# Decoder trunk on one core: a transposed residual, RMS factors applied to results, and the FFN in two passes

**Profile.** How to read it: one execution, slowest core, us unless ns; L and a number is a source line. 1 busy time by engine, 2 the same in 40 slices (tenths; PEclk the granted TensorE clock), 3 DMA queues, 4 the chain that set the end, 5 groups by cost and what they waited for, 6 DMA issues and landing times.

```text
span 1075.4 us, 17437 instructions
## 1 busy us (share of the span) xinstructions
PE 1028.6 (96%) x7220; PEld 957.5 (89%) x7223; DVE 577.1 (54%) x605; ACT 477.2 (44%) x575; POOL 29.9 (3%) x43
## 2 busy tenths in 40 slices
PE   5999999899998999999899999998999889999997
PEld 4999999799997999999799999996998779999996
DVE  4445454685485445454645454547556654454544
ACT  4434344574364444344534444344535544343442
POOL 2000000000000000000000000003001000000000
PEclk9999999999999999999999999999999989999999
DMA  9474554564335464654554655645552443746551
GB/s 321 161 233 151 200 189 162 173 200 157 118 119 194 140 233 154 197 190 161 172 186 144 221 169 182 200 152 177 157 158 79 136 144 132 230 143 211 178 173 39
DMA packets 137145, 183.79 MB, mean 171 GB/s; under 512 B 3028, under 2 KB 122008, under 8 KB 136984
## 3 DMA queue, kind: packets, MB, share of 16 engines
q1 hardware_dynamic: 135792, 179.51, 50.6%
q10 hardware_dynamic: 1224, 3.75, 1.0%
q0 software_dynamic: 96, 0.03, 0.0%
HBM read 182.24 MB, written 1.05 MB: 170 GB/s over the span
## 4 chain that ended last, share of the span: by engine, by line
PE 90%; DVE 5%; ACT 2%; POOL 1%; issue 1%; DMA 1%; DVEq 0%; POOLq 0%; SPq 0%; ACTq 0%
PE ch L915 20%; PE ch L917 20%; PE ch L916 20%; PE acc L915 9%; PE acc L916 9%; PE acc L917 9%; DVE w_lo L588 1%; DVE x_lo L617 1%; ACT w_hi L376 1%; DVE xn L609 1%; DMA xs<-in_x 1%; POOL act L345 1%; PE ch L957 1%; ACT xn L393 1%; PE acc L1046 1%
## 5 line engine op out<-in xcount | busy, mean ns | idle before, releaser
L915 PE MATMUL ch<-x_hi,w_hi 128*128 128x256 f32 x1760 | 502.1, 285 | 4.8 <-DVE x_lo L617 3.3
L916 PE MATMUL ch<-x_lo,w_hi 128*128 128x256 f32 x1760 | 499.3, 284 | 0.0
L917 PE MATMUL ch<-x_hi,w_lo 128*128 128x256 f32 x1760 | 499.3, 284 | 0.0
L588 DVE TENSOR_TENSOR w_lo<-raw,w_hi 128x2048 fp32r<-128x2048 f32 x163 | 374.6, 2322 | 141.0 <-ACT w_hi L376 140.7
L376 ACT ACTIVATE w_hi<-raw 128x2048 fp32r<-128x2048 f32 x168 | 320.3, 1908 | 131.7 <-PE acc L917 131.7
L915 PEld LDWEIGHTS ch<-x_hi,w_hi 128*128 128x128 f32 x1760 | 339.3, 193 | 10.0 <-DVE x_lo L617 3.6
L916 PEld LDWEIGHTS ch<-x_lo,w_hi 128*128 128x128 f32 x1760 | 339.2, 193 | 2.0 <-issue 0.2
L917 PEld LDWEIGHTS ch<-x_hi,w_lo 128*128 128x128 f32 x1760 | 339.0, 193 | 0.0
L643 DVE TENSOR_TENSOR act<-ch,mix 128x256 f32<-128x256 f32 x88 | 37.4, 425 | 268.9 <-PE ch L917 268.9
L915 PE MATMUL acc<-w_hi,y_hi 128*128 128x512 f32 x416 | 163.4, 393 | 0.4
L916 PE MATMUL acc<-w_lo,y_hi 128*128 128x512 f32 x416 | 162.7, 391 | 0.0
(11 more groups left out here) (167 smaller groups left out, 491.4 us busy)
## 6 DMA issues: line engine op xcount, KB each, us to landing
raw<-in_ffn_w_in SPq DMA_DIRECT2D x88, 1024.0 KB, 5.4
raw<-in_ffn_w_out SPq DMA_DIRECT2D x44, 1024.0 KB, 4.9
raw<-in_ab_w_in SPq DMA_DIRECT2D x14, 1024.0 KB, 5.0
raw<-in_cd_w_in SPq DMA_DIRECT2D x14, 1024.0 KB, 5.4
raw<-in_ab_w_out SPq DMA_DIRECT2D x4, 1024.0 KB, 4.8
raw<-in_cd_w_out SPq DMA_DIRECT2D x4, 1024.0 KB, 5.0
gains<-in_ffn_norm ACTq DMA_DIRECT2D x4, 512.0 KB, 3.7
cst<-in_consts SPq DMA_DIRECT2D x1, 1216.0 KB, 13.2
```

The costliest lines, as they stand in the source:

```text
L588: v.tensor_tensor(w_lo[:, pos, :], raw[:, pos, :], w_hi[:, pos, :].bitcast(F32), ALU.subtract).then_inc(lo_done, 1)
L915: pe.matmul(dst, l_hi, r_hi, start=start, stop=False, skip_group_check=True)
L916: pe.matmul(dst, l_hi, r_lo, start=False, stop=False, skip_group_check=True)
L917: return pe.matmul(dst, l_lo, r_hi, start=False, stop=stop, skip_group_check=True)
```

**Starting point.**

| quantity | value |
|---|---|
| median of three runs | 1082.59 us |
| span of the profiled execution | 1075.4 us |
| mean granted TensorE clock | 0.991 |
| busy: PE, DVE, ACT | 1028.6, 577.1, 477.2 us |
| chain that ended last: PE, DVE, ACT, POOL | 90%, 5%, 2%, 1% |

**Computes.**

```python
def rms_norm(x, gain):
    return x * lax.rsqrt(jnp.mean(x * x, axis=-1, keepdims=True) + 1e-6) * gain

def swiglu(x, w_in, w_out):
    gate, up = jnp.split(x @ w_in, 2, axis=-1)
    return (jax.nn.silu(gate) * up) @ w_out

for layer in range(2):
    x = x + 0.5 * swiglu(rms_norm(x, ffn_norm[layer, 0]), ffn_w_in[layer, 0], ffn_w_out[layer, 0])
    h = rms_norm(x, mix_norm[layer])
    x = x + (mixer_ab(h, ...) if layer % 2 == 0 else mixer_cd(h, ...))
    x = x + 0.5 * swiglu(rms_norm(x, ffn_norm[layer, 1]), ffn_w_in[layer, 1], ffn_w_out[layer, 1])
return rms_norm(x, final_norm)

def mixer_ab(h, w_in, w_out, ...):     # w_in 1024 x 3584, w_out 1024 x 1024
    q, f_pre, i_in, g, sc_b, sc_c, sc_u = jnp.split(h @ w_in, 7, axis=-1)
    ...                                # a gated linear recurrence | a gated short convolution
def mixer_cd(h, w_in, w_out, ...):     # the same sizes, and 8 columns of gates
    ...                                # a matrix memory with a max-stabiliser | causal attention
```

**Change tried.** The residual is kept transposed (`xT`, channels on the partitions). The input of a product is split without the RMS factor, with the gain only; sums of squares run over `ssq` on VectorE, one matmul with ones makes the mean per token, and the factor is multiplied onto the results when they leave PSUM (`rb`; `rcol` where tokens are on the partitions). The FFN keeps all 22 hidden blocks and multiplies by `w_out` in a second pass of four quarters, each three slots of 8, 8 and 6 blocks and 256 output columns. All products have 256 token columns with the weight stationary, apart from the three value projections, which now have 512 columns. The zero matmuls, the six rounds of transposes and the tile `acc` of the FFN are gone, and the order of the mixers' slots and steps is another.

```diff
-        xs = sb("xs", [P, T, D])
-        xn = sb("xn", [P, T, D])
+        xT = sb("xT", [P, KD, S])
+        x_hl = sb("x_hl", [P, KD, 2, S], F32R)
...
+PARTS = [(0, 8), (8, 16), (16, 22)]
...
+            def round_slot(n):
+                ae.wait_ge(slot_in[n % RING], 16 * (n // RING + 1))
+                if n >= RING:
+                    ae.wait_ge(*used_up[n - RING])
+                ae.activation(w_hi[:, n % RING, 0:width(n)], raw[:, n % RING, 0:width(n)], ACT.Copy).then_inc(hi_done, 1)
+
+            def next_input(m, d):
+                ae.wait_ge(x_new, 8 * (m - 1) + d + 1)
+                if m < 6:
+                    ae.activation(x_hl[:, d, 0, :], xT[:, d, :], ACT.Copy, scale=norm_gain(m, d)).then_inc(xh_ready, 1)
+                squares(m, d)
...
 # VectorE
+            def ffn(p):
+                for i in range(ITER):
+                    a = banks(g + 2 * i)
+                    if i == 0:
+                        token_rows(p)
+                    v.wait_ge(chunk, 2 * (g + 2 * i) + 2)
+                    own(v.tensor_tensor(tt[:, :, :], ch[:, a:a + 2, 0:S], both(rb[:, :]), ALU.mult))
+                    v.sem_inc(ch_free[(g + 2 * i) % 2], 2)
+                    v.sem_inc(g_ready, 1)
+                    rest(n + 2 * i + 3)
...
+                for q in range(4):
+                    last = n + 2 * ITER + 3 * q + 2
+                    rest(last + 1)
+                    rest(last + 2)
+                    gq = g + 2 * ITER + q
+                    for j in range(2):
+                        d = 2 * q + j
+                        v.wait_ge(chunk, 2 * gq + j + 1)
+                        own(v.tensor_tensor(tt[:, j, :], ch[:, banks(gq) + j, 0:S], rb[:, :], ALU.mult))
+                        v.sem_inc(ch_free[gq % 2], 1)
+                        own(v.tensor_tensor(xT[:, d, :], xT[:, d, :], tt[:, j, :], ALU.add))
+                        v.sem_inc(x_new, 1)
+                    if q < 3:
+                        rest(last + 3)
+                    new_input(p + 1, q)
+                    if q == 3:
+                        end_of_phase(p, last + 3)
+
+            def new_input(m, q):
+                for d in (2 * q, 2 * q + 1):
+                    if m < 6:
+                        low_input(m, d, xT[:, d, :])
+                    add_square(m, d)
...
 # TensorE
-            def part(pos, t, half, r, k, start, stop):
-                c, w = slice(t * P, (t + 1) * P), slice(512 * half, 512 * half + 512)
-                return three(acc[:, 2 * t + half, :], y_hi[:, k, c], y_lo[:, k, c], slot2(w_hi, pos)[:, r, w], slot2(w_lo, pos)[:, r, w], start, stop)
+            def three(bank, n, k, j, rhs, start, stop):
+                dst = ch[:, bank, 0:S]
+                pe.matmul(dst, w_at(w_hi, n, k, j), rhs[:, 0, :], start=start, stop=False, skip_group_check=True)
+                pe.matmul(dst, w_at(w_hi, n, k, j), rhs[:, 1, :], start=False, stop=False, skip_group_check=True)
+                return pe.matmul(dst, w_at(w_lo, n, k, j), rhs[:, 0, :], start=False, stop=stop, skip_group_check=True)
+
+            def in_slot(g, n, m, form, between=None, first=False):
+                pe.wait_ge(lo_done, n + 1)
+                open_banks(g)
+                if first:
+                    for k in range(KD):
+                        pe.wait_ge(xl_ready, 8 * m + k + 1)
+                        if k == 6 and between is not None:
+                            between()
+                        for j in range(2):
+                            ins = form(banks(g) + j, n, k, j, x_hl[:, k, :, :], k == 0, k == KD - 1)
+                            if k == KD - 1:
+                                ins.then_inc(chunk, 1)
...
+                for q in range(4):
+                    gq = g + 2 * ITER + q
+                    open_banks(gq)
+                    for part, (k0, k1) in enumerate(PARTS):
+                        ns = n + 2 * ITER + 3 * q + part
+                        pe.wait_ge(lo_done, ns + 1)
+                        for j in range(2):
+                            for k in range(k0, k1):
+                                if q == 0 and j == 0 and k % 2 == 0:
+                                    pe.wait_ge(y_ready, fi + k // 2 + 1)
+                                ins = three(banks(gq) + j, ns, k - k0, j, y_ffn[:, k, :, :], k == 0, k == YK - 1)
+                            if part == 2:
+                                ins.then_inc(chunk, 1)
+                        if part < 2:
+                            ins.then_inc(w_used, 1)
-            def norm(m):
-                for t in range(T):
-                    for half in range(2):
-                        pe.wait_ge(xn_ready, 4 * m + 2 * t + half + 1)
-                        for k in range(4):
-                            ins = pe.transpose(ch[:, 2 * t + half, k * P:(k + 1) * P], xn[:, t, (4 * half + k) * P:(4 * half + k + 1) * P], ident)
-                        ins.then_inc(tp_ready, 1)
...
+            def out_slots(p, ks, y_count):
+                for q in range(4):
+                    n, g = SLOT0[p] + 14 + q, GROUP0[p] + N_GROUPS_OF[PHASES[p][0]] - 4 + q
+                    pe.wait_ge(lo_done, n + 1)
+                    open_banks(g)
+                    if q == 0:
+                        for i, k in enumerate(ks):
+                            if i % 2 == 0:
+                                pe.wait_ge(y_l, y_count[i // 2])
+                            for j in range(2):
+                                ins = three(banks(g) + j, n, k, j, y_mix[:, k, :, :], i == 0, i == KD - 1)
```

More of the change, by code:

```diff
@@ new lines, in ab_group, with cd_group, banks, freed @@
+        def ab_group(s):
+            return GROUP0[1] + (s if s < 2 else 2 if s < 4 else s - 1)
+        def cd_group(s):
+            return GROUP0[4] + (s if s < 8 else 8 if s < 10 else 9 if s < 12 else s - 2)
+        def banks(g):
+            return 2 * (g % 2)
+        def freed(g):
+            return 2 * (g // 2) + 2
+        def ffn_index(p):
+            return sum(PHASES[q][0] == "ffn" for q in range(p))
+        used_up = []
+        unmarked = 0
+        for p, (kind, _) in enumerate(PHASES):
+            for s in range(N_SLOTS_OF[kind]):
+                if kind == "ffn" and s >= 2 * ITER:
+                    q, part = divmod(s - 2 * ITER, len(PARTS))
+                    g = 2 * ITER + q if part == len(PARTS) - 1 else None
+                elif kind == "ffn":
+                    g = s
+                elif kind == "ab":
+                    g = None if s == 2 else ab_group(s) - GROUP0[1] if s < 14 else s - 1
+                else:
+                    g = None if s in (8, 10) else cd_group(s) - GROUP0[4] if s < 14 else s - 2
+                if g is None:
+                    unmarked += 1
+                    used_up.append((w_used, unmarked))
+                else:
+                    used_up.append((chunk, 2 * (GROUP0[p] + g) + 2))
@@ L268, in build, with both @@
+        def both(ap):
+            return ap.unsqueeze(1).broadcast_to([P, 2, S])
         block = ctx.enter_context(nc.Block())
@@ L298, in mixer @@
[L298 to L308, removed]
@@ new lines, in token_diag, with token_rows, begin @@
+            def token_diag(m):
+                v.wait_ge(rc_ready, m + 1)
+                for t in range(T):
+                    ins = v.tensor_scalar(diag[:, t * P:(t + 1) * P], ident, rcol[:, t:t + 1], None, ALU.mult)
+                ins.then_inc(dg_ready, 1)
+            def token_rows(m):
+                v.wait_ge(rb_mm, m + 1)
+                own(v.tensor_copy(rb[:, :], acc[:, 2, 0:S]))
+                v.sem_inc(rb_ready, 1)
+            def begin():
+                v.wait_ge(prow_t, 1)
+                own(v.tensor_copy(pcol[:, :], ch[:, 3, 0:N_ROWS]))
+                v.sem_inc(pcol_ready, 1)
+                c = slice(0, SLOT // 2)
+                v.wait_ge(first_hi, 1)
+                v.tensor_tensor(w_lo[:, 0, c], raw[:, 0, c], w_hi[:, 0, c].bitcast(F32), ALU.subtract).then_inc(first_lo, 1)
+                for b in range(4):
+                    v.wait_ge(xh_ready, 2 * b + 2)
+                    for j in range(2):
+                        low_input(0, 2 * b + j, acc[:, b, j * S:(j + 1) * S])
+                c = slice(SLOT // 2, SLOT)
+                v.wait_ge(hi_done, 1)
+                v.tensor_tensor(w_lo[:, 0, c], raw[:, 0, c], w_hi[:, 0, c].bitcast(F32), ALU.subtract).then_inc(lo_done, 1)
+                rest(1)
+                for d in range(KD):
+                    add_square(0, d)
+                rest(2)
+                mean_square(0)
+                token_diag(0)
@@ new lines, in mixer_ab @@
+                token_rows(1)
+                evacuate(ab_group(0), b_f[:, 0:2, :])
+                rest(n + 3)
+                forget(0)
+                evacuate(ab_group(1), b_f[:, 2:4, :])
+                rest(n + 4)
+                forget(1)
+                rest(n + 5)
+                cumulate(0)
+                cumulate(1)
+                rest(n + 6)
```

(213 more changed lines are left out.)

1102 lines of the change are left out of this document (506 added, 596 removed).

**Outcome.** Faster: a run takes 1.2% less time than it did.

The kernel after takes 1068.21 us, the median of four runs (1067.36 to 1068.6); beside it the kernel before takes 1082.2 us (1080.5 to 1082.97). The ratio is 0.9883, with a 95% interval of 0.9858 to 0.9908: faster by 1.2%, or 14 us, where 27.6 us were forecast. The change is clear of the noise, but it is under 2%: by a margin of 2% the two kernels count as the same. The traced execution took 1068.37 us and has a span of 1066.4 us, against 1075.4 us before.

The account below looks back on a forecast made before the run. TensorE was taken to bound the kernel, its matmuls gapless inside phases. From 1082.6 us, +14 for the matmuls' form and -42 at the boundaries, with 5 gained and 5 taken back elsewhere, gave 1054.6, said as 1055 us, range 1043 to 1073.

Parts of the forecast that it names:

- The time that could be gained at the boundaries: At the five phase boundaries: about 50 us without a product, 1.5 us allowed for each after the change, so -42 us.
- the 6.6 us addition on GpSimd: Ahead of the second mixer's gates: counted among the boundaries' about 50 us without a product.
- The wait on the last hidden values: A wait of about 1.4 us, counted among the five boundaries' about 50 us without a product.
- What is left at a boundary: Time without a product remaining at each phase boundary after the change: 1.5 us allowed.
- the start and the mixers' old waits give 5 us: At the kernel's start and in the mixers' old waits: a gain of 5 us.
- the new order: End of both mixers: last values pass gate, rounding and subtraction with 4.3 us of matmuls ahead; takes 5 us back.
- The narrow form: Output projections: 1,248 wide matmuls become pairs of 256 columns, each pair 0.013 us dearer, +16 us.
- the value projections: Some 144 pairs of narrow matmuls there become wide: -2 us.
- The rival way, in which each of the 16 quarters of the second pass stalls: Second pass: slot splits stall each quarter 3 us, boundaries keep 2 more each, giving 1113 us; chance of slower 0.09.

**Why the prediction was wrong.**

**The direction and the main cause were right.** The kernel is faster because TensorE no longer stands still at the five phase boundaries. The residual is kept transposed and the RMS factor is applied to results, so the new phase multiplies the channel blocks that are ready while the last two are being made, 36 matmuls or 4.3 us of work. The time without a product at the five boundaries fell from 38.4 to 5.4 us. With TensorE made to wait at each phase start for the whole new input and its RMS factor, and nothing else changed, the new kernel took 1113.3 us, 45 us more, and was 3.0% slower than the kernel before the change. The size of the whole was wrong, though: 27.6 us were forecast and 14 us came, about half. 1068.2 us still lies inside the range of 1043 to 1073 us, but a gain of 1.2% is under a margin of 2%, an outcome that had been given 0.04 against 0.87 for faster. In the traces the sum of the terms is 35.4 us gained at the boundaries and in the middle FFNs, 9.1 lost to the form of the matmuls and 17.2 lost at the start, in the mixers and at the end. That makes 9 us, the difference of the two traced spans; the medians of the timed runs differ by 5 us more. This extra was not forecast, and by it the total looks better than its terms.

**The time that could be gained at the boundaries was counted too high.** The forecast put 50 us without a product there and 42 us of gain. The trace before has 38.4 us. The largest error is the 6.6 us addition on GpSimd ahead of the second mixer's gate matmul. It stood in the chain, so it was counted, but the mixer's first slot, 5.8 us of products, ran beside it from 733.6 us on, and TensorE waited 0.8 us for it. The wait on the last hidden values was put at about 1.4 us and is 0.4 us in each FFN. The forecast does not say how its parts make 50, so the rest of the error can't be placed; the stretches of its table that begin at 201.7 and 726.9 us also hold 5 and 5.8 us of products. What is left at a boundary was forecast as 1.5 us and is 0.9 to 1.5. Beside the 33.0 us of the boundaries 2.4 us went inside the two middle FFNs, 0.8 of them that wait and some 0.8 products at the lower clock. So this term gave 35 us in the trace, 7 us less than forecast.

**The step that failed most is "the start and the mixers' old waits give 5 us", and the new order takes just these 5 back.** Together that was zero, and it measured 17 us against the change: 9.6 us in the first mixer, 3.0 us in the second, 2.7 us at the start, 1.9 us in the last FFN and at the end. The forecast had no term for the clock, and part of the 17 us is just that: products 0.21 us apart and not 0.12, at half clock, cost 1.6 us in the first mixer and 3.4 us in the second, where none of the kernel before's products is slowed.

The forecast had seen the place in the mixers, the last values going through gate, rounding and subtraction with 4.3 us of matmuls ahead of them, but not what stands between them in the in-order queues: the split of a weight slot, 1.9 us on ScalarE and then 2.3 us on VectorE, wanted only two slots later. TensorE stood idle for 5.6 and 5.1 us in the first output slot of the two mixers, the 0.8 and 1.6 us ahead of its first matmul among them. With that split moved behind the values and nothing else changed the kernel took 1061.3 us, 6.9 us less. By its trace some 4 us of these are shorter gaps, and some 3 us are products that had run at half clock behind the longer gaps and now run at full clock. The rest of the first mixer's loss is two waits of 0.9 and 1.6 us ahead of its sixth and seventh input slots, where earlier results leave PSUM only after other work in the queues of ScalarE and VectorE; that is read from the trace only. The 1.9 us in the last FFN and at the end are mostly the end: from the start of the last product to the end of the span 9.5 us pass, and some 7 us before. No experiment was made on it.

**The start was expected to gain and lost.** The first product comes at 14.5 us where it came at 18.6. But TensorE then has no product from 27.1 us until the third weight slot's first at 32.8 us. Its banks are those of the first results, which may leave PSUM only when multiplied by the RMS factor, and this factor hangs on eight squares, a slot's split in between, and a round over GpSimd and TensorE. The products behind this wait start at the lower clock as well, which costs 1.9 us, against 1.5 us of such spacing behind the first product before. Postponing the factor moved a wait from before the first product to after the second slot. This too is from the trace, without an experiment of its own.

**The narrow form costs what was forecast in the kernel before, and less in the kernel after.** Twice as many matmuls of half the width in the output projections were forecast at +16 us, less 2 us for the value projections. Done alone in the kernel before, it cost 16.5 us. For the kernel after that makes +14 us forecast. There the narrow matmuls of the FFN's second pass start 0.1178 us apart and not 0.120, so the products' spacings add up to 9.1 us more, 5 us less than forecast. Why these are 2 ns closer isn't settled. The Trainium skill, "TensorE: Matmul & The Clock Gate", section "Back-to-back issue gap", gives columns / 2.4 GHz + 2.5 ns for a matmul by itself; by that the rewriting would cost an estimated 3 us (1,248 x 2.5 ns). These matmuls do not stand by themselves but come in a stream with their weight loads, 0.120 us apart for 256 columns and 0.2275 for 512; the run measured five times the estimate for float32r, and the measurement decides.

**The rival way, in which each of the 16 quarters of the second pass stalls, did not happen.** The forecast's way to a slower kernel was that the second pass would wait for its weight slots, 3 us in each quarter. It takes 62.2 us in each of the middle FFNs, which is 528 matmuls at 0.1178 us and nothing else, and no more than 63.1 us in the other two: the ring of three slots holds even with parts of 36 matmuls.

**What to carry to other kernels.**

When one engine is busy 96% of the span, list the stretches in which it has no product and check for each step in the chain whether the engine really stands still beside it; a long step on another engine may be covered by work that was already queued. When serial work is taken off a boundary, look at what shares the in-order queues with the values that now come last: a slot's split of 4.2 us placed one step too early cost 6.9 us in two places, some 3 us of it because the longer gaps left the next matmuls at half clock. A factor that is applied to results later also holds the results' banks until it is known.

**What the runs showed of the hardware.**

The clock has a part in what a gap costs. In the kernel with the overlap taken out the granted clock fell to 0.5 (1.2 GHz) at all five boundaries, in gaps of 7.9 to 8.9 us in which TensorE had only small float32 products, and was still there when the next phase began, and 41.6 us of gaps cost 9 us more than their length. The Trainium skill, "TensorE: Matmul & The Clock Gate", section "What's actually happening", says that an idle array falls to half its clock; the trace agrees, with 0.53 over the 5.76 us behind an 8.97 us gap.

Shorter gaps did it too. In the kernel after, the gap of 3.8 us ahead of the first mixer's last values was followed by 16 matmuls 0.21 us apart at a clock of 0.52, and the one of 3.5 us in the second mixer by 16 at 0.50. With the slot's split moved these gaps were 1.9 and 1.5 us, and the clock stayed at 1.00 behind them.

The kernel before shows the same, but not at every boundary. In its trace, at its FFN to FFN boundary (us, length, PE busy, clock, DMA):

```profile
531.00:533.00 2.00, 1.31 (x8) 1.00 1.03 362
533.00:535.00 2.00, 1.35 (x7) 0.72 0.33 113
535.00:537.00 2.00, 0.45 (x3) 0.50 0.22 82
537.00:539.00 2.00, 1.73 (x6) 0.50 0.51 188
539.00:541.00 2.00, 2.00 (x12) 0.58 0.28 56
```

At three of the five boundaries of that trace the clock stayed at 1.00 through gaps of 6.9 to 7.6 us, while in the kernel before with the narrow form, which has the same boundaries, it fell at four of the five. The kernel before was timed between 1077.5 and 1083.0 us over all comparisons, the kernel after between 1067.4 and 1068.6. Every traced execution whose own time is known took 1.8 to 2.1 us more than its span, so the traced one of before, with a span of 1075.4 us, was probably one of the fastest. The mean granted clocks of seven timed runs of the kernel before go the same way: 0.982 in three of them, which took 1081.9 to 1082.3 us; 0.988 to 0.990 in three, with 1080.3 to 1081.3 us; 0.991 in the fastest, with 1077.5 us, and 0.991 in the traced one as well. The kernel after has 0.988 or 0.989 in all four runs. That is probably where the 5 us lie by which the medians differ more than the spans: the kernel before loses varying time to a clock that falls at some boundaries or other. The kernel after has no gap of that length at a boundary, but it isn't free of the lower clock, as its start and its mixers show (6.9 us of wider spacing in its trace, against 2.8 us in the traced one of before). No run here isolates the clock, so this stays an argument.
